# VectorE makes unit 3's low part ahead of expert 1's low token parts

**Profile.** The page is one execution under the profiler, slowest core; times in us unless marked ns, Lnnn a source line. Parts: engine busy times, 40 slices in busy tenths (PEclk is TensorE's granted clock), DMA queues, the critical chain, the costliest instruction groups (busy, mean ns, idle before and its releaser), DMA issues.

```text
span 613.5 us, 9212 instructions
## 1 busy us (share of the span) xinstructions
PE 587.7 (96%) x3238; PEld 473.6 (77%) x3238; DVE 423.1 (69%) x786; ACT 325.5 (53%) x539; POOL 220.2 (36%) x240
## 2 busy tenths in 40 slices
PE   6999999999999999999999999999989999999992
PEld 3888788879777777777777888888777788888871
DVE  4898314893578563554742379457889899999967
ACT  5864332231453434544243327135678899899853
POOL 3609986996001800000000000014653885651210
PEclk9999999999999999999999999999999999999997
DMA  9998524220532232122322335984499999999855
GB/s 303 164 239 196 116 69 139 69 69 21 138 119 69 69 103 70 46 59 68 104 69 69 99 88 142 308 295 149 161 326 410 377 384 383 383 390 383 305 115 176
DMA packets 89234, 111.10 MB, mean 181 GB/s; under 512 B 19613, under 2 KB 66879, under 8 KB 89192
## 3 DMA queue, kind: packets, MB, share of 16 engines
q1 hardware_dynamic: 79088, 93.61, 47.4%
q0 software_dynamic: 7136, 14.73, 8.8%
q10 hardware_dynamic: 2968, 2.22, 1.4%
HBM read 101.55 MB, written 14.75 MB: 190 GB/s over the span
## 4 chain that ended last, share of the span: by engine, by line
PE 80%; DVE 6%; SPq 4%; DMA 4%; ACT 3%; issue 2%; DVEq 0%; ACTq 0%
PE bank L1678 22%; PE bank L1680 21%; PE bank L1679 21%; PE bank L1861 2%; DMA raw<-in_w_mem_kv 2%; PE bank L1835 2%; PE bank L1848 2%; PE bank L2088 2%; PE bank L1796 1%; SPq L464 1%; DMA xf<-acc_scratch 1%; PE bank L1981 1%; DVE w_lo L1020 1%; SPq L453 1%; DVE e_lo L1565 1%
## 5 line engine op out<-in xcount | busy, mean ns | idle before, releaser
L1020 DVE TENSOR_TENSOR w_lo<-raw,w_hi 128x1024 fp32r<-128x1024 f32 x55 | 74.2, 1350 | 101.3 <-ACT w_hi L571 100.8
L1678 PE MATMUL bank<-h_hi,w_hi 128*128 128x512 f32 x320 | 128.3, 401 | 0.1
L1680 PE MATMUL bank<-h_hi,w_lo 128*128 128x512 f32 x320 | 124.9, 390 | 0.0
L1679 PE MATMUL bank<-h_lo,w_hi 128*128 128x512 f32 x320 | 124.6, 389 | 0.0
L1565 DVE TENSOR_TENSOR e_lo<-eraw,e_hi 128x2048 fp32r<-128x2048 f32 x47 | 106.9, 2300 | 4.7 <-ACT e_hi L822 4.5
L822 ACT CAST e_hi<-eraw 128x2048 fp32r<-128x2048 f32 x48 | 92.1, 1919 | 11.7 <-PE bank L1680 11.7
L571 ACT CAST w_hi<-raw 128x1024 fp32r<-128x1024 f32 x55 | 57.5, 1045 | 33.7 <-PE bank L1680 33.7
L2337 POOL TENSOR_TENSOR wcf<-wcf,prt 128x160 f32<-128x160 f32 x1 | 0.5, 455 | 194.6 <-DMA wcf<-in_moe_w_fine 194.6
L1680 PEld LDWEIGHTS bank<-h_hi,w_lo 128*128 128x128 f32 x320 | 60.1, 188 | 13.0
L1678 PEld LDWEIGHTS bank<-h_hi,w_hi 128*128 128x128 f32 x320 | 60.2, 188 | 12.4 <-issue 0.7
L1679 PEld LDWEIGHTS bank<-h_lo,w_hi 128*128 128x128 f32 x320 | 60.2, 188 | 11.4
(11 more groups left out here) (412 smaller groups left out, 1246.4 us busy)
## 6 DMA issues: line engine op xcount, KB each, us to landing
raw<-in_w_in SPq DMA_DIRECT2D x40, 512.0 KB, 3.9
eraw<-in_moe_w_gate SPq DMA_DIRECT2D x32, 512.0 KB, 14.6
eraw<-in_moe_w_up SPq DMA_DIRECT2D x32, 512.0 KB, 17.5
eraw<-in_moe_w_down SPq DMA_DIRECT2D x32, 512.0 KB, 16.6
raw<-in_w_out SPq DMA_DIRECT2D x8, 512.0 KB, 3.7
x_sb<-in_x SPq DMA_DIRECT2D x4, 512.0 KB, 5.2
raw<-in_w_mem_kv SPq DMA_DIRECT2D x4, 512.0 KB, 14.3
raw<-in_w_br_na SPq DMA_DIRECT2D x4, 512.0 KB, 3.5
```

Of the source, the lines that this page charges most:

```text
L1020: dve.tensor_tensor(v(l_, o, [1, 1024]), v(raw, 1024 * (c % RAW), [1, 1024]), raw32(v(h_, o, [1, 1024])), SUB).then_inc(sem("w_lo_done"), 1)
L1678: pe.matmul(dst, w[0], x[0], start=first, stop=False)
L1679: pe.matmul(dst, w[0], x[1], start=False, stop=False)
L1680: return pe.matmul(dst, w[1], x[0], start=False, stop=last)
```

**Timings so far.**

| what | value |
|---|---|
| median of 3 runs | 615.74 us |
| the profiled execution's own time | 615.17 us |
| its span on the core | 613.5 us |
| mean granted TensorE clock | 0.994 |
| TensorE matmuls busy | 587.7 us (96%) |
| VectorE busy | 423.1 us (69%) |
| ScalarE busy | 325.5 us (53%) |
| GpSimd busy | 220.2 us (36%) |
| low parts of expert units, VectorE (L1565), x47 | 106.9 us, 2300 ns each |
| high parts of expert units, ScalarE (L822), x48 | 92.1 us, 1919 ns each |

**Task.**

```python
x = x + merged @ w_out[l]
h2 = rms_norm(x, norm_ffn[l])
...
# hierarchical_moe: 16 experts in 4 groups, 2 chosen for each token, FF = 256
g = jnp.einsum('sd,edf->sef', hb, w_gate)
u = jnp.einsum('sd,edf->sef', hb, w_up)
a = jax.nn.silu(g) * u * cb[:, :, None]
return jnp.einsum('sef,efd->sd', a, w_down)
```

**Patch.** In VectorE's list, the low part of unit 3 (the second half of expert 1's gate and up) is made right behind that of unit 2, before step 0. In step 0 it stood behind the low parts of expert 1's tokens and expert 0's activation; there it is left out. ScalarE's list, which makes the high part of unit 3 ahead of step 0, is the same, and so are TensorE's and SyncE's.

```diff
         unit_lo(2, 2, 2)
+        unit_lo(3, 3, 0)
 
         def step(e0, i=None):
...
             if not peeled or e < 15:
-                unit_lo(3 * e + 3, (n0 + 1) % EU, 0)
+                if not peeled or e >= 1:
+                    unit_lo(3 * e + 3, (n0 + 1) % EU, 0)
                 unit_lo(3 * e + 4, (n0 + 2) % EU, 1)
```

**Forecast.** The prediction took TensorE as the engine the rest follows, waiting for expert 1's low token parts. It added a 0.4 us delay to 615.74 us for 616.1 us, between 615.4 and 617.0.

**After the run.** The kernel needs nearly the same time, 0.2% more.

The changed kernel took 617.17 us (median of 22 runs, 615.68 to 619.54) against 615.99 us for the kernel before in the same rounds (615.24 to 617.75): ratio 1.002, 95% interval 1.0011 to 1.0028. That is 0.2% slower, clear of the noise. The runs after are spread: 11 of 22 lie above 617 us, against 1 of 22 before. A single profile of such a kernel shows one of its outcomes, so the spread is part of the result.

A forecast was written before the change was run, and what follows sets the result against it.

The forecast's parts named there:

- The 0.4 us at expert 1: Ahead of expert 1: unit 3's 2.29 us subtraction overruns VectorE's idle 1.70 us, so expert 1 starts 0.4 us later.
- The shift reaches the end: From about 482 us to the end: TensorE is busy throughout, so the 0.4 us delay passes to the kernel's end.
- No wait of these rows is for a transfer: TensorE's listed matmul waits: none is for a transfer, so earlier reloads of the weight buffers gain nothing.
- The slower way it named: Weight reloads up to 2 us sooner pass GpSimd's lists and gathers; 1.5 us wait, 617.7 us; slower overall had chance 0.12.

**Why the prediction was wrong.**

The prediction was 616.1 us, no change within 0.2%; the kernel took 617.17 us, ratio 1.002 (1.0011 to 1.0028). The main cause is two conditions that the kernel before met and the changed one often misses: TensorE's clock staying up over the wait ahead of expert 1, and expert 4's tokens landing before TensorE wants them. With more warm-up matmuls at the opening, which take its clock out of the question, the changed kernel took 618.13 us (ratio to the kernel before 1.0034). Two remedies were added to that: six more matmuls in its idle time ahead of expert 1, and the loads of the token lists ahead of a 512 KB store in GpSimd's list. With both it took 615.87 us (1.0004), with the idle time alone filled 617.94 us (1.0034), and with the lists alone moved 617.12 us (1.0014).

- **The 0.4 us at expert 1 was right.** The prediction said that unit 3's subtraction overruns VectorE's idle 1.70 us and starts expert 1 that much later. The trace has 0.40 us more from expert 0's first matmul to expert 1's, and TensorE's wait grew from 1.62 to 2.03 us. With only half of the subtraction made early the wait was 1.62 us again and the time that of the kernel before (ratio 1.0002).
- **"The shift reaches the end" as 0.4 us was the step that failed.** It took a wait as costing its length. The longer idle time can also bring TensorE's clock down: in an execution with 2.02 us idle (the lists moved, the idle time not filled) the granted clock was 0.50 from 450 to 452 us, matmuls started 0.43 instead of 0.23 us apart, and the stretch to the next turning took 4.67 us instead of 3.07. That is 1.6 us on top, four times the wait's growth. It doesn't come in every run: two profiles with the same idle time kept the full clock.
- **"No wait of these rows is for a transfer" was true and misleading.** The kernel before didn't wait for expert 4's tokens, but by only 1.4 us: the gather was issued at 463.38, landed 7.1 us later, and the turning began at 471.86. After, the margin was 0.2 us, and with the idle time filled the trace shows a wait of 2.29 us with the half clock behind it. There the gather started during a subtraction of VectorE and its issue took 2.84 us; in the kernel before it started 1.6 us ahead of that subtraction and took 1.07. A wait that is absent from the list has a margin, and the prediction didn't look for it.
- **The slower way it named had the right victim and the wrong cause.** It said that earlier weight reloads would get ahead of the lists and gathers, for 617.7 us, with a small chance. With half of unit 3's subtraction made early, the reload that unit 4 sets free was issued 12.7 us behind expert 0's start (12.1 in the changed kernel, 13.8 before), and nothing was lost; with both remedies it was issued at 12.1 us, and the time was that of the kernel before. What delays the lists is VectorE itself: GpSimd's indirect scatter took 1.88 us instead of 0.96 and its gather 2.86 instead of 1.04 when they started during a 2.3 us subtraction, and the loads of the lists are then issued closer behind a 512 KB store of GpSimd's. Issued 4.5 us behind that store (the kernel before) the lists landed 5.2 to 5.7 us behind their issue, at 3.2 us (the changed kernel) 6.0 to 6.4, and at 1.7 us (the changed kernel with the opening filled) 7.2 to 7.7. With the lists ahead of the store it was 4.9 to 5.8 us; they were not issued earlier (15.2 and 15.6 us behind expert 0's start, against 14.5 and 16.0 without the move), but landed sooner.

The Trainium skill, "SBUF — State Buffer", section "Who interferes with whom", says that a VectorE instruction with two SBUF inputs contends with a GpSimd instruction that reads SBUF. The trace agrees: the subtraction has two such inputs, and the indirect issues that met it took 1.88 and 2.86 us instead of 0.96 and 1.04.

What stays open: how much of the changed kernel's own 1.2 us is the clock and how much the gather. Its one profile shows neither loss, and has a lower clock in the opening instead (0.66 from 10 to 20 us). Filling the opening took nothing off: the kernel before then took the same time (ratio 0.9998), the changed one 618.13 us. None of the seven longer runs of the changed kernel with the opening filled has a profile, so where the clock fell in them, and why one of them took 619.59 us at a mean clock of 0.993, isn't shown. Nor is it shown what the two remedies would give the kernel before.

**What to carry to other kernels.**

Before a slot of idle time is filled, look at what else uses it: here GpSimd issued its list transfers while VectorE stood idle. Give each wait that is absent from the profile its margin (landing against first use), and count a longer idle time of TensorE at the clock's price as well as at its own. Where runs of one kernel spread over 4 us, one profile is one outcome, and each suspected cause has to be taken away alone and then together with the others.

**What the runs showed of the hardware.**

- 2.02 us without matmuls, behind 24 matmuls and eight short transposes in a row, was followed by 1.2 GHz in one profile (granted clock 0.50) and by full clock in another; 4.35 us was followed by 1.2 GHz as well. Each of these slow stretches, and the one behind the 2.29 us wait, cost 1.6 us.
- GpSimd's indirect issues for lists and tokens that start 0.05 us or more into one of VectorE's 2.3 us subtractions end 0.83 to 0.96 us behind it in all nine profiles, however far into it they start (449.29 against 448.46 us in the changed kernel with the opening filled). Those that start between 0.01 us ahead of a subtraction and 0.04 us into it take 1.04 to 1.07 us (449.65 against 449.66 us in the kernel before, 1.04 us). A plain store of the same engine took 0.60 us at 450.69 us, in the midst of that subtraction.
